# First transfers in pieces, two output tiles side by side for four contraction tiles, nine warming products instead of eleven

**Trace summary.** The page is one execution under the profiler, slowest core; times in us unless marked ns, Lnnn a source line. Parts: engine busy times, 40 slices in busy tenths (PEclk is TensorE's granted clock), DMA queues, the critical chain, the costliest instruction groups (busy, mean ns, idle before and its releaser), DMA issues. The chain is left out here.

```text
span 369.3 us, 6539 instructions
## 1 busy us (share of the span) xinstructions
PE 361.5 (98%) x2579; PEld 338.0 (92%) x2579; DVE 289.9 (79%) x394; ACT 222.9 (60%) x407; POOL 145.0 (39%) x110
## 2 busy tenths in 40 slices
PE   8999999999999999999999999999999999999994
PEld 8999989899899899899899999999998889988883
DVE  4897997836578587465846999888499999869986
ACT  6895975886436427527859932884949228470522
POOL 1030075268838626933385043702551763000000
PEclk9999999999999999999999999999999999999998
DMA  7997226421310332414710101433304024030353
GB/s 275 404 405 265 89 82 149 134 95 59 114 59 2 115 121 73 161 58 142 220 57 3 57 2 60 148 138 116 114 3 170 0 75 155 2 117 2 114 202 144
DMA packets 21374, 43.36 MB, mean 117 GB/s; under 512 B 4664, under 2 KB 9184, under 8 KB 21088
## 3 DMA queue, kind: packets, MB, share of 16 engines
q1 hardware_dynamic: 21200, 42.88, 33.5%
q10 hardware_dynamic: 144, 0.07, 0.1%
HBM read 38.07 MB, written 4.87 MB: 116 GB/s over the span
## 5 line engine op out<-in xcount | busy, mean ns | idle before, releaser
L590 PE MATMUL ps<-x_hi,w_hi 128*128 128x344 f32 x258 | 83.3, 323 | 0.0
L590 PE MATMUL ps<-x_hi,w_lo 128*128 128x344 f32 x258 | 82.4, 319 | 0.0
L590 PE MATMUL ps<-x_lo,w_hi 128*128 128x344 f32 x258 | 82.4, 319 | 0.0
L1495 POOL TENSOR_TENSOR w_lo<-w_stage,w_hi 128x1024 fp32r<-128x1024 f32 x9 | 24.8, 2757 | 75.3 <-ACT w_hi L1050 62.2
L590 PEld LDWEIGHTS ps<-x_hi,w_hi 128*128 128x128 f32 x258 | 48.5, 188 | 1.1 <-issue 0.6
L590 PEld LDWEIGHTS ps<-x_lo,w_hi 128*128 128x128 f32 x258 | 48.4, 188 | 0.0
L590 PEld LDWEIGHTS ps<-x_hi,w_lo 128*128 128x128 f32 x258 | 48.5, 188 | 0.0
L713 PE MATMUL ps<-x_hi,w_hi 128*128 128x258 f32 x128 | 36.9, 288 | 0.0
L713 PE MATMUL ps<-x_lo,w_hi 128*128 128x258 f32 x128 | 36.2, 283 | 0.0
L713 PE MATMUL ps<-x_hi,w_lo 128*128 128x258 f32 x128 | 36.2, 283 | 0.0
L713 PEld LDWEIGHTS ps<-x_lo,w_hi 128*128 128x128 f32 x128 | 24.2, 189 | 0.0
(11 more groups left out here) (395 smaller groups left out, 1094.0 us busy)
## 6 DMA issues: line engine op xcount, KB each, us to landing
w_stage<-in_w_tiles SPq DMA_DIRECT2D x9, 512.0 KB, 3.6
mixT<-in_xT SPq DMA_DIRECT2D x8, 516.0 KB, 8.8
w_stage<-in_w_tiles SPq DMA_DIRECT2D x16, 256.0 KB, 3.1
x_ring<-in_x_all SPq DMA_DIRECT2D x6, 512.0 KB, 3.9
o_y<-zT SPq DMA_DIRECT2D x5, 512.0 KB, 2.9
zT<-in_w_mem SPq DMA_DIRECT2D x4, 512.0 KB, 12.6
cache<-in_kc SPq DMA_DIRECT2D x8, 256.0 KB, 3.0
cache<-in_vcT SPq DMA_DIRECT2D x8, 256.0 KB, 3.6
```

What stands on the lines that cost most here:

```text
L590: last = pe.matmul(ps[:, bank, 0:GN], w[:, slot, wk], xx[:, k, cols], start=(x == 0 and n == 0), stop=(x == KT - 1 and n == 2))
L1495: pool.tensor_tensor(w_lo[:, slot, :], w_stage[:, slot, :], w_hi[:, slot, :].bitcast(F), ALU.subtract).then_inc(wlo_done, 1)
```

**Starting point.**

| | before |
|---|---|
| median of 3 runs | 370.82 us (370.03 to 370.98) |
| the profiled execution, its span | 371.09 us, 369.3 us |
| PE busy | 361.5 us (98% of the span) |
| DVE busy | 289.9 us (79%) |
| ACT busy | 222.9 us (60%) |
| transfers from 2 to 32 us | about 390 GB/s, engines fully busy |

**Reference program.**

```
h = rmsnorm(x, g_pre);  z = h @ w_in            # (1032 x 1024) @ (1024 x 2432)
u, v, ga, xb, gb, q, gc = split(z)
out_a = u * (tril(w_s) @ rmsnorm(v) + b_s) * silu(ga)
out_b = rg_lru(causal_conv(xb)) * silu(gb)
out_c = softmax(q @ k_mem.T / 8) @ v_mem * silu(gc)
y = x + rmsnorm(concat(out_a, out_b, out_c) @ w_out, g_post)
```

**Change tried.**

`WF` goes from two to four column tiles, so that `w_first` holds the weights of k = 0 to 3. It is loaded in four pieces: k = 0 of both output tiles, k = 1 of both, k = 2 and 3 of m = 0, k = 2 and 3 of m = 1. The x tile of k = 0 is loaded in two pieces, the first group of 344 tokens and the other two. PE goes through k = 0 to 3 for both output tiles and then through k = 4 to 7 for either one. ACT and DVE split the weights in the same pieces; the rest of the weights of m = 0 comes between x of k = 3 and k = 4, that of m = 1 after x of k = 7. The warming products go from 11 to 9. The new transfers signal on semaphores that later transfers use too, whose waits are raised by 16 each.

```diff
-WF = 2 * P
+WF = 4 * P
-WARM = 11
+WARM = 9
...
# SP
-            sp.dma_start(w_first, d["w_first"]).then_inc(wfirst_in, 16)
-            for k in range(KT):
-                if k in (2, 3):
-                    sp.dma_start(w_stage[:, k - 2, WF:DM], d["w_tiles"][k - 2, :, WF:DM]).then_inc(w_in[k - 2], 16)
+            def load_k(k):
                 sp.dma_start(mixT[:, k, :], d["xT"][:, k, :]).then_inc(ktile_in[k], 16)
+            def load_rest_of_first(m):
+                sp.dma_start(w_stage[:, m, WF:DM], d["w_tiles"][m, :, WF:DM]).then_inc(w_in[m], 16)
+            k0, k1, k23 = slice(0, P), slice(P, 2 * P), slice(2 * P, WF)
+            sp.dma_start(w_first[:, :, k0], d["w_first"][:, :, k0]).then_inc(wfirst_in, 16)
+            sp.dma_start(mixT[:, 0, 0:GN], d["xT"][:, 0, 0:GN]).then_inc(ktile_in[0], 16)
+            sp.dma_start(mixT[:, 0, GN:TT], d["xT"][:, 0, GN:TT]).then_inc(xrest_memn_in, 16)
+            sp.dma_start(w_first[:, :, k1], d["w_first"][:, :, k1]).then_inc(wfirst1_in_kv_stored, 16)
+            load_k(1)
+            sp.dma_start(w_first[:, 0, k23], d["w_first"][:, 0, k23]).then_inc(wfirst2_in_conv_stored, 16)
+            load_k(2)
+            sp.dma_start(w_first[:, 1, k23], d["w_first"][:, 1, k23]).then_inc(wfirst3_in_vs_stored, 16)
+            load_k(3)
+            load_rest_of_first(0)
+            for k in range(4, KT):
+                load_k(k)
+            load_rest_of_first(1)
             sp.wait_ge(wlo_done, 1)
             load_w(2, 0)
...
# PE
             def start_tiles(m, k):
+                if k in (1, 2):
+                    pe.wait_ge(wfirstlo_done, 2 * k + m + 1)
                 if k == WF // P:
                     pe.wait_ge(wlo_done, m + 1)
...
             for k in range(1, KT):
                 start_tiles(0, k)
-                if k < 3:
+                if k < WF // P:
                     start_tiles(1, k)
-            for k in range(3, KT):
+            for k in range(WF // P, KT):
                 start_tiles(1, k)
...
# ACT
+            def high_first(m, kk):
+                act.activation(w_hi[:, m, kk], w_first[:, m, kk], ACT.Copy).then_inc(wfirsthi_done, 1)
+            def high_rest_of_first(m):
+                act.wait_ge(w_in[m], 16)
+                act.activation(w_hi[:, m, WF:DM], w_stage[:, m, WF:DM], ACT.Copy).then_inc(whi_done, 1)
...
             act.wait_ge(wfirst_in, 16)
             for m in range(2):
-                act.activation(w_hi[:, m, 0:WF], w_first[:, m, :], ACT.Copy).then_inc(wfirsthi_done, 1)
+                high_first(m, slice(0, P))
             act.wait_ge(par_in, 16)
-            for k in range(2):
-                act.wait_ge(ktile_in[k], 16)
-                high_x_groups(k)
-            for k in range(2, KT):
...
+            act.wait_ge(ktile_in[0], 16)
+            high_x_groups(0, 0, 1)
+            act.wait_ge(xrest_memn_in, 16)
+            high_x_groups(0, 1)
+            act.wait_ge(wfirst1_in_kv_stored, 16)
+            for m in range(2):
+                high_first(m, slice(P, 2 * P))
+            act.wait_ge(ktile_in[1], 16)
+            high_x_groups(1)
+            act.wait_ge(wfirst2_in_conv_stored, 16)
+            high_first(0, slice(2 * P, WF))
+            act.wait_ge(ktile_in[2], 16)
+            high_x_groups(2)
+            act.wait_ge(wfirst3_in_vs_stored, 16)
+            high_first(1, slice(2 * P, WF))
+            act.wait_ge(ktile_in[3], 16)
+            high_x_groups(3)
+            high_rest_of_first(0)
+            for k in range(XG, KT):
                 act.wait_ge(ktile_in[k], 16)
+                act.activation(x_hi[:, k, :], mixT[:, k, :], ACT.Copy, scale=pc("g_pre", k)).then_inc(xhi_done, 1)
+            high_rest_of_first(1)
...
# DVE: the low parts, in the same order
+            for m in range(2):
+                low_first(m, slice(0, P), m + 1)
+            low_x_groups(0)
+            for m in range(2):
+                low_first(m, slice(P, 2 * P), m + 3)
+            low_x_groups(1)
+            low_first(0, slice(2 * P, WF), 5)
+            low_x_groups(2)
+            low_first(1, slice(2 * P, WF), 6)
+            low_x_groups(3)
+            low_rest_of_first(0)
...
+            low_rest_of_first(1)
+            dve.wait_ge(wfirstlo_done, 6)
```

More of the change, by code:

```diff
@@ L331, in pc @@
             return par[:, PAR[name] + i:PAR[name] + i + n]
-        par_in, tables_in, memn_in = map(sem, ("par_in", "tables_in", "memn_in"))
+        par_in, tables_in, xrest_memn_in = map(sem, ("par_in", "tables_in", "xrest_memn_in"))
         memT_in = [sem(f"memT_in{i}") for i in range(4)]
@@ L344, in build @@
         y_stored = [sem(f"y_stored{i}") for i in range(2)]
-        kv_stored, conv_stored, side_stored, vs_stored = map(sem, (
-            "kv_stored", "conv_stored", "side_stored", "vs_stored"))
+        wfirst1_in_kv_stored, wfirst2_in_conv_stored, side_stored, wfirst3_in_vs_stored = map(sem, (
+            "wfirst1_in_kv_stored", "wfirst2_in_conv_stored", "side_stored", "wfirst3_in_vs_stored"))
         const_set, wlo_done, xsq_done, whi_done, xhi_done = map(sem, (
@@ L434, in _ @@
                 sp.dma_start(w_mem[:, kk, :], d["w_mem"][:, kk, :]).then_inc(wm_in[i], 16)
-            sp.dma_start(mem_nat, d["mem_nat"]).then_inc(memn_in, 16)
+            sp.dma_start(mem_nat, d["mem_nat"]).then_inc(xrest_memn_in, 16)
             sp.wait_ge(wlo_done, 2)
@@ L468, in _ @@
             sp.wait_ge(kv_done, 2)
-            sp.dma_start(d["o_kv"], kv).then_inc(kv_stored, 16)
+            sp.dma_start(d["o_kv"], kv).then_inc(wfirst1_in_kv_stored, 16)
             for n in range(4):
@@ L490, in _ @@
                     sp.wait_ge(ev_done, 8 + 4 * j)
-                sp.dma_start(d["o_conv"][:, j, :], zT[:, 2 + j, NT - 3:TT]).then_inc(conv_stored, 16)
+                sp.dma_start(d["o_conv"][:, j, :], zT[:, 2 + j, NT - 3:TT]).then_inc(wfirst2_in_conv_stored, 16)
             sp.dma_start(d["o_st"], pc("st_conv", 0, 72)).then_inc(side_stored, 16)
@@ L513, in _ @@
                     sp.dma_start(wsT[:, :, :], d["wsT"]).then_inc(tables_in, 16)
-                    sp.wait_ge(conv_stored, 48)
+                    sp.wait_ge(wfirst2_in_conv_stored, 64)
                     sp.wait_ge(conv_done, 3)
@@ L524, in _ @@
             sp.wait_ge(vn_done, 3)
-            sp.dma_start(d["o_vs"], v_tok[P - NS:P, 8, :]).then_inc(vs_stored, 16)
+            sp.dma_start(d["o_vs"], v_tok[P - NS:P, 8, :]).then_inc(wfirst3_in_vs_stored, 16)
             sp.wait_ge(wlo_done, gn(16))
@@ L577, in _ @@
             sp.wait_ge(y_stored[1], 16 * 4)
-            sp.wait_ge(kv_stored, 16)
-            sp.wait_ge(conv_stored, 48)
+            sp.wait_ge(wfirst1_in_kv_stored, 32)
+            sp.wait_ge(wfirst2_in_conv_stored, 64)
             sp.wait_ge(side_stored, 48)
-            sp.wait_ge(vs_stored, 16)
+            sp.wait_ge(wfirst3_in_vs_stored, 32)
         @block.tensor
@@ L1055, in _, with high_x_groups @@
             act.dma_start(par[:, :], d["par"]).then_inc(par_in, 16)
+            def high_first(m, kk):
[3 more added lines that the diff above has]
+                act.activation(w_hi[:, m, WF:DM], w_stage[:, m, WF:DM], ACT.Copy).then_inc(whi_done, 1)
+            def high_x_groups(k, first=0, last=NG):
+                for g in range(first, last):
+                    cols = slice(g * GN, (g + 1) * GN)
+                    act.activation(x_hi[:, k, cols], mixT[:, k, cols], ACT.Copy, scale=pc("g_pre", k)).then_inc(xghi_done, 1)
@@ L1066, in _ @@
-            for k in range(2):
-                act.wait_ge(ktile_in[k], 16)
-                high_x_groups(k)
-            for k in range(2, KT):
-                if k < 4:
-                    act.wait_ge(w_in[k - 2], 16)
-                    act.activation(w_hi[:, k - 2, WF:DM], w_stage[:, k - 2, WF:DM], ACT.Copy).then_inc(whi_done, 1)
-                act.wait_ge(ktile_in[k], 16)
[L1074 to L1077, removed]
+            act.wait_ge(ktile_in[0], 16)
@@ L1085, in _ @@
             act.activation(sum_hi, probs[:, :], ACT.Copy).then_inc(sum_done, 1)
-            act.wait_ge(memn_in, 16)
+            act.wait_ge(xrest_memn_in, 32)
             for mt in range(MT):
@@ L1275, in _ @@
             act.wait_ge(conv_done, 3)
-            act.wait_ge(conv_stored, 48)
+            act.wait_ge(wfirst2_in_conv_stored, 64)
             for g in range(NG):
@@ L1301, in _ @@
             act.wait_ge(c_done, NPAIR)
-            act.wait_ge(kv_stored, 16)
+            act.wait_ge(wfirst1_in_kv_stored, 32)
             strip_highs(strips[1], ((lead, lead, 2), (tail, tail, 0)))
@@ L1687, in low_w, with low_first, low_rest_of_first @@
                                          ALU.subtract)
-            for m in range(2):
-                dve.wait_ge(wfirsthi_done, m + 1)
-                dve.tensor_tensor(w_lo[:, m, 0:WF], w_first[:, m, :], w_hi[:, m, 0:WF].bitcast(F),
+            def low_first(m, kk, made):
+                dve.wait_ge(wfirsthi_done, made)
```

(16 more changed lines are left out.)

**After the run.** Run time stayed within half a per cent, up by 0.44%.

| | before | after |
|---|---|---|
| median of 6 runs | 370.81 us (370.03 to 371.02) | 372.44 us (371.98 to 372.53) |
| ratio, after to before | | 1.0044 (95% interval 1.0033 to 1.0055) |
| the profiled execution, its span | 371.09 us, 369.3 us | 372.5 us, 370.8 us |
| first real product of PE | 5.90 us | 5.07 us |
| first product of k = 1 | 8.83 us | 10.29 us |

The kernel became slower by about 1.6 us, though its first product starts 0.83 us earlier. Rows of the timeline of the kernel after, in the order of its events and with the rows between them left out (start, us, engine, instruction, idle before and its releaser), show where that went; they answer to the earlier trace rows.

A forecast was written before the change was run, and what follows sets the result against it. TensorE, busy 98% of the span, was taken to bound the kernel. Gains of 1.0 us at the first product and 0.2 us of short waits made 1.2 us, 0.1 lost on the way: 369.7 us, between 368.9 and 370.9.

The forecast's parts named there:

- The first product: Kernel start: ACT begins x at 4.25 us, TensorE's first product comes at 4.9 us instead of 5.90, 1.0 us gained.
- the 1.2 us worked out from 390 GB/s: Kernel start: 472 KB less ahead of ACT's first work on x, worth 1.2 us, limited by parameters arriving at 4.10 us.
- The 18 instructions of the shorter warming: Before the first product: warming instructions at 0.20 us each, 18 of them ending at 4.66 us, in time.
- so PE should stay fed: First contraction tiles: each gives TensorE about 2.8 us of products while ACT needs about 2 us, so TensorE keeps working.
- The prediction's strongest way to the other side: Kernel start: small 512-byte-row pieces land slowly, TensorE starts no earlier, then waits; about 371.5 us; chance of slower 0.07.
- The two short waits at 13.21 and 16.24 us: TensorE's early waits: most goes away because weights and x are then ahead of it, 0.2 us gained.
- It should move along and give nothing back: TensorE's later 0.6 us wait for DVE: that DVE stretch starts from TensorE's results, so no time gained or lost.

**Why the prediction was wrong.**

**The main cause.** Loading the first weights and the first x tile in pieces delays the next thing that TensorE needs, the x tile of k = 1 (the second of the eight contraction tiles). It lands at 8.96 us instead of by 6.7 us, and TensorE waits 1.66 us for it. That is more than the 0.83 us by which its first product starts earlier (5.07 instead of 5.90 us). With the pieces alone, and the order of the products as before, the kernel took 1.0040 times the time of before (1.0024 to 1.0055); the whole change took 1.0044 (1.0033 to 1.0055). With the change as it is but the weights of k = 0 and 1 in one transfer again, the tile landed at 8.02 us, TensorE waited 0.65 us, and the kernel took 1.0016 (1.0004 to 1.0029): most of the loss goes with the pieces of the weights.

**The first product: right, in part by luck.** The prediction put it at 4.9 us and ACT's first work on x at 4.25 us, because ACT cannot start before the parameters, which were there at 4.10 us in the kernel before; it was 5.07 and 4.43 us. But that bound did not hold: the parameters were there at 2.75 us, and ACT waited for the first piece of x, which came 0.83 us earlier than the whole tile had, not the 1.2 us worked out from 390 GB/s. The 18 instructions of the shorter warming were to end at 4.66 us; they took 4.06 us and ended at 5.11 us, just as the first product began. No run changed the warming alone, but TensorE shows no wait there.

**The step that failed: "so PE should stay fed".** The prediction held that once TensorE has started, the engines that feed it keep up. This was checked against ACT's time only, about 2 us for each contraction tile against 2.8 us of products, and the arrival of the x tile of k = 1 was never priced. The 390 GB/s of the long stretch of large transfers was taken for the small ones too. They moved 257 GB/s from 2 to 5 us and 265 GB/s from 5 to 8 us, against 352 and 362 before. From the first product to the first of k = 1 it took 5.22 us instead of 2.93, 2.29 us more: 1.66 us is the wait for this tile, and 0.38 us of the rest falls where TensorE comes to the second piece of the first tile (1.42 us instead of 1.04 after its first product), for which ACT waited 0.84 us.

**Why the tile is late: shown in part.** The first five issues of the changed kernel hold SyncE's queue for 0.43 to 0.70 us each, not in the order of their sizes. The tile of k = 1 went from third to fifth in the queue, with the same 772 KB ahead of it, and from 1.7 to 3.25 us. That is 1.5 of the 2.5 us by which it landed later; the other 0.9 us passed between issue and landing (5.7 us instead of 4.7). With two of the five issues moved to ACT's queue, pieces and rows unchanged, the tile was issued at 2.18 us and landed at 7.7 us, the rate from 5 to 8 us was 378 GB/s, and no wait for it was left; that kernel took 1.0025 times the time of before, since its first product then started at 6.67 us. The Trainium skill, "DMA: Bandwidth & Descriptors", section "Issuing engines are not separate DMA queues", says that issuing on several engines saves only the sequencer's time to initiate a transfer, usually small beside the transfer. Here that time was not small: 0.56 and 0.70 us for pieces of 128 KB, which at the 362 GB/s of before would move in about 0.4 us (an estimate). The trace agrees with the rule and not with "usually". But the time of the issue is not all of it. From 2 to 8 us the transfer engines were busy for 0.87 and 0.91 of the time, against 0.91 and 1.03 before, while the rate fell by about a quarter; so they did not mainly stand idle for want of issued work, each byte took them longer, and no run shows why.

**The rows of 512 bytes.** The prediction's strongest way to the other side was that small pieces with such rows land so slowly that TensorE starts no earlier and then waits for the second contraction tile, at about 371.5 us. The wait came, and the time went that way and 0.9 us beyond it; TensorE did start earlier, though, and small rows alone are not shown to be the cause. With contiguous rows of 1 KB the wait fell to 1.00 us and the kernel took 1.0032 times the time of before, but its issues were shorter too (the tile was issued at 2.65 us). With two of the issues on ACT's queue and the rows of 512 bytes kept, the tile landed at 7.7 us and TensorE, which had started 1.6 us later, did not wait for it. With the first x tile whole and the weights in pieces the kernel took 1.0055 times the time of before: the split of x is not what costs.

**The two short waits at 13.21 and 16.24 us, of which most was to go: right, a little small.** Both are gone. TensorE's lateness falls from 1.46 us at k = 1 to 1.08 us at 19 us, which is 0.38 us where the prediction had 0.2.

**"It should move along and give nothing back": wrong by 0.37 us.** This was said of the later wait of 0.6 us for DVE, at 66 to 72 us. TensorE is 1.08 us late until 66 us and 1.45 us from 72 us on. In the new order the first output tile ends later, so ACT waits 0.95 us before it splits the weights of the third tile; its second four squares start 2.50 us later (25.73 against 23.23 us). ACT and DVE stay behind: two products of DVE that ended at 54.86 us end at 56.66 us, and a pair of GpSimd's subtractions that starts beside the second of them takes 2.47 instead of 1.75 us. GpSimd's next instruction, which had ended before a DVE addition that TensorE needs, then starts 0.12 us ahead of it, and another starts 0.24 us ahead of a second addition. The two additions take 1.70 and 1.59 us instead of 1.22 each. The 0.48 us of the first is made up for where DVE waits for TensorE, 0.37 us instead of 0.86; the 0.37 us of the second is what TensorE loses. That the order of the work brings this about is shown by the runs; the steps between are read from the two traces. With the pieces alone and the old order both additions took 1.22 us, and with the order kept and the pieces undone TensorE lost 0.33 us there again. The rows are those of before, of the change (with GpSimd's) and of the pieces alone, in this order:

```profile
56.96 1.22 DVE L1769 TENSOR_TENSOR mixT<-t_sums,zT 128x1032 f32<-128x1032 f32 x1
...
61.16 1.22 DVE L1774 TENSOR_TENSOR t_sums<-t_sums,zT 128x1032 f32<-128x1032 f32 x1
```

```profile
57.92 0.74 POOL L1563 TENSOR_TENSOR w_lo<-w_stage,w_hi 128x256 fp32r<-128x256 f32 x1
58.04 1.70 DVE L1815 TENSOR_TENSOR mixT<-t_sums,zT 128x1032 f32<-128x1032 f32 x1
...
62.01 0.74 POOL L1563 TENSOR_TENSOR z_r<-w_stage,z_r 128x256 fp32r<-128x256 f32 x1
62.25 1.59 DVE L1820 TENSOR_TENSOR t_sums<-t_sums,zT 128x1032 f32<-128x1032 f32 x1
```

```profile
58.30 1.22 DVE L1806 TENSOR_TENSOR mixT<-t_sums,zT 128x1032 f32<-128x1032 f32 x1
...
62.50 1.22 DVE L1811 TENSOR_TENSOR t_sums<-t_sums,zT 128x1032 f32<-128x1032 f32 x1
```

**The sum.** In the profiled executions: 0.83 us earlier at the front, 2.29 us lost up to k = 1, 0.38 us of waits removed, 0.37 us lost at 66 to 72 us; -0.83 + 2.29 - 0.38 + 0.37 = 1.45 us.

**What stays open.** How much of the delay is the time of the issue and how much the transfers themselves: the tile landed 5.5 to 5.8 us after its issue in the seven changed kernels and 4.7 us after it in the kernel before, each seen once, and no run kept the pieces while issuing all of them at the times of before. And why the kernel with the first weights and the first x tile whole and the new order started its first product only at 6.69 us, though its first three transfers were issued as before; it took 1.0019 times the time of before. A single trace of these first microseconds can thus differ by 0.8 us (6.69 against 5.90 us) for a cause that no run shows.

**What to carry to other kernels.**

When the first transfers are cut so that the first product starts sooner, follow the second and the third thing that the engine needs as well: their place in the issuing queue, and when they land. A rate read from a stretch of large transfers that are all queued already (390 GB/s here) did not hold for small transfers at the start (257 to 265 GB/s). An earlier start of the bounding engine is worth nothing if it then waits for a tile that now lands later.

**What the runs showed of the hardware.**

**An issue held the queue for about half a microsecond, and its time did not follow its bytes.** It held SyncE for 0.70 and 0.56 us for 128 KB in rows of 512 bytes, and for 0.38 and 0.43 us for the same bytes in rows of 1 KB. In the kernel before, the first two x tiles of 516 KB took 0.90 us together; later in the changed kernel one such tile took 0.86 us.

**Of two engines that start at once, either may come first, and 0.7 us hang on it.** At about 69 us a subtraction of DVE and one of GpSimd start within 0.04 us of each other. The DVE and GpSimd rows of the changed kernel, then of the kernel with the pieces alone:

```profile
69.00 2.34 DVE L1810 TENSOR_TENSOR z_r<-zT,x_r 128x1032 fp32r<-128x1032 f32 x1
...
68.96 1.28 POOL L1570 TENSOR_TENSOR w_lo<-w_stage,w_hi 128x512 fp32r<-128x512 f32 x1 [0.24 <-ACT w_hi L1165]
```

```profile
68.89 1.22 DVE L1801 TENSOR_TENSOR z_r<-zT,x_r 128x1032 fp32r<-128x1032 f32 x1
...
68.86 2.40 POOL L1563 TENSOR_TENSOR w_lo<-w_stage,w_hi 128x512 fp32r<-128x512 f32 x1 [0.24 <-ACT w_hi L1158]
```

In the first GpSimd takes 1.28 us and DVE 2.34; in the second DVE takes 1.22 us and GpSimd 2.40. One of them runs as if alone, and the other takes about as long as both together. In the profiled execution of the kernel before DVE took 2.34 us as well, so the comparison of the traces of before and after is not touched by it. DVE also went first with two of the issues on ACT's queue; in the other six traces GpSimd did. Where DVE went first, TensorE gained at that place: 0.69 us with the pieces alone. The recorded starts do not tell which comes first: GpSimd's is 0.03 or 0.04 us earlier in all eight traces. Each kernel was traced once, so it is not shown whether chance or the kernel decides. A single trace can therefore hold 0.7 us that may have nothing to do with the change, and the timed runs rank such kernels better. The Trainium skill, "SBUF — State Buffer", section "SBUF: two separate sides", calls the port pair that these two engines share an exclusive lock that the first one holds for its whole instruction; the 2.34 and 2.40 us agree. The additions of 1.70 and 1.59 us fit it too: 0.62 and 0.50 us of GpSimd's instruction were left when they began, and they took 0.48 and 0.37 us longer than the 1.22 us of before.
